# Last attention of a two-block model: the gates' product turned round, the block embedding added by VectorE, the masks moved into VectorE's row maximum

### What is the reference?

```python
def compress_blocks(t, blk_idx, pe, w1, b1, w2, b2):
    blocks = t[:, blk_idx] + pe[None, None, :, None, :]
    B_, n = blocks.shape[:2]
    flat = jnp.moveaxis(blocks, 3, 2).reshape(B_, n, N_KV, CMP_LEN * HEAD_DIM)
    return jax.nn.gelu(flat @ w1 + b1) @ w2 + b2

def cmp_attention(q, kc, vc, pos):
    s = jnp.einsum('blghd,bngd->bghln', q, kc)
    blk_end = jnp.arange(n_cmp) * CMP_STRIDE + CMP_LEN - 1
    mask = blk_end[None, :] <= pos[:, None]
    p = masked_softmax(s, mask)              # NEG = -1e30 outside the mask
    ...

def nsa_mixer(h, w_qg, w_o, kc, vc, ks, vs, kw, vw):
    proj = h @ w_qg
    q = proj[..., :ATT_WIDTH].reshape(B_, L, N_KV, HPG, HEAD_DIM) * (HEAD_DIM ** -0.5)
    gates = jax.nn.sigmoid(proj[..., ATT_WIDTH:g_end])      # 3 branches x 16 heads
    z = proj[..., g_end:]
    ...
    o = jnp.sum(gates * jax.nn.silu(z) * o_br, axis=2)
    return o.reshape(B_, L, ATT_WIDTH) @ w_o
```

### Which lines change?

The 48 gate columns become the stationary side and the 256 tokens the moving one; the result is copied to SBUF and turned by two transposes ahead of the sigmoid. VectorE adds the block embedding to copies of the key and value rows (one with the embedding's first 16 positions, one with its last 16), and the matmuls with the embedding columns go away. The compression is issued between tiles 11 and 15 of the key/value product. In each head the four matmuls that add the causal mask and the two that add the blocks' mask go away, and VectorE adds the masks in the instruction that takes the row maximum, written back in place. VectorE's loop over the first three groups is written out. The declarations of semaphores are left out below.

```diff
@@ -304,8 +304,9 @@
         nsa_at = r.at
         W1 = [r(CMP_L, P), H[:].rearrange("p a b -> p (a b)").rearrange("p (a b) -> p a b", b=P)]
         W2 = r(2, P)
-        GC = r(KV * NCMP)
-        b1e = r(2)
+        GC = r(2, KV * NCMP)
+        KB = SQ[:, 0:2 * KV, :]
+        gate_rows = sd[0:48, 0, :]
         r = Region(nsa_at)
         O = r(KT, T)
         Qg = r(HPG, T)
@@ -317,6 +318,7 @@
         PTc = r(2, P, parts=16)
         SZn = H[:, 0:6, :].rearrange("p (a b) c -> p a b c", a=2)
         ot = r(3, T)
+        mask = r(3, P)
         mx, sm, rc = r(6), r(6), r(6)
 
 
@@ -890,13 +892,45 @@
                 uses[b] += 4
             norm_sums("l1")
             meet(pe, met)
+            nb = KV * NCMP
+
+            def compress(b):
+
+                pe.wait_ge(s("w1_loaded"), 64)
+                pe.wait_ge(s("cmp_added"), b + 1)
+                for l in range(CMP_L):
+                    last = mm((WC, WD)[b][:, 0:nb], W1[b][:, l, :],
+                              (KVT[:, b * KV:(b + 1) * KV, l:l + 16 * (NCMP - 1) + 1:16] if l < 16 else
+                               KB[:, b * KV:(b + 1) * KV, l:l + 16 * (NCMP - 1) + 1:16]),
+                              start=(l == 0), stop=(l == CMP_L - 1))
+                last.then_inc(s("cmp_in_psum"), 1)
+
+            def compress_out(b):
+
+                pe.wait_ge(s("cmp_gelu"), b + 1)
+                mm((WC, WD)[b][:, 64:64 + nb], W2[:, b, :], GC[:, b, :], start=True, stop=True)\
+                    .then_inc(s("cmp2_in_psum"), 1)
+
             for c in range(24):
                 gemm_split("kv", c // 8, c % 8, c, banks[c % 4][:, 0:T], c % 4, uses[c % 4] + c // 4,
                            rows=KT if c == 0 else None)
+                if c == 11:
+                    compress(0)
+                if c == 12:
+                    compress(1)
+                    compress_out(0)
+                if c == 13:
+                    compress_out(1)
+                if c == 15:
+                    pe.wait_ge(s("kc_ready"), 2)
+                    for g in range(KV):
+                        last = nc.tensor.transpose(WA[0:NCMP, P * g:P * g + P], VCt[:, g, :], ident[:])
+                    last.then_inc(s("vc_in_psum"), 1)
             for b in range(4):
                 uses[b] += 6
 
             pe.wait_ge(s("kv_ready"), 6 * KV)
+            pe.wait_ge(s("vc_ready"), 1)
             for g in range(KV):
                 if g >= 2:
                     pe.wait_ge(s("vr_ready"), g - 1)
@@ -907,35 +941,16 @@
                                                    KVT[:, (3 + 2 * b) * KV + g, P * kt:P * kt + P], ident[:])
                 last.then_inc(s("vr_in_psum"), 1)
 
-            nb = KV * NCMP
-            pe.wait_ge(s("w1_loaded"), 64)
-            for b in range(2):
-                for l in range(CMP_L):
-                    mm(WC[:, 64 * b:64 * b + nb], W1[b][:, l, :],
-                       KVT[:, b * KV:(b + 1) * KV, l:l + 16 * (NCMP - 1) + 1:16],
-                       start=(l == 0), stop=(l == CMP_L - 1))
-                for l in range(CMP_L):
-                    last = mm(WC[:, 128 + b:129 + b], W1[b][:, l, :], V("cmp_pe")[:, CMP_L * b + l:CMP_L * b + l + 1],
-                              start=(l == 0), stop=(l == CMP_L - 1))
-                last.then_inc(s("w1b_used"), 1)
-            for b in range(2):
-                pe.wait_ge(s("cmp_gelu"), b + 1)
-                mm(WC[:, 192 + 64 * b:192 + 64 * b + nb], W2[:, b, :], GC, start=True, stop=True)\
-                    .then_inc(s("cmp2_in_psum"), 1)
-                pe.wait_ge(s("kc_ready"), b + 1)
-            pe.wait_ge(s("vr_ready"), KV)
-            for g in range(KV):
-                last = nc.tensor.transpose(WA[0:NCMP, P * g:P * g + P], VCt[:, g, :], ident[:])
-            last.then_inc(s("vc_in_psum"), 1)
-
             for k in range(KT):
                 pe.wait_ge(s("h_ready"), 2 * KT + k + 1)
+                for part in (Hhi, Hlo):
+                    last = mm(WD[0:48, 0:T], wg[:, k, :], part[:, k, :].bitcast(F32),
+                              start=(k == 0 and part is Hhi), stop=(k == KT - 1 and part is Hlo))
+            last.then_inc(s("gt_in_psum"), 1)
+            pe.wait_ge(s("gates_copied"), 1)
             for tt in range(2):
-                for k in range(KT):
-                    for part in (Hhi, Hlo):
-                        last = mm(WB[:, 64 * tt:64 * tt + 48], part[:, k, P * tt:P * tt + P].bitcast(F32), wg[:, k, :],
-                                  start=(k == 0 and part is Hhi), stop=(k == KT - 1 and part is Hlo))
-            last.then_inc(s("gt_in_psum"), 1)
+                last = nc.tensor.transpose(WB[:, 64 * tt:64 * tt + 48], gate_rows[:, P * tt:P * tt + P], ident[0:48, 0:48])
+            last.then_inc(s("gates_turned"), 1)
             meet(pe, met)
 
             for g in range(KV):
@@ -957,12 +972,10 @@
                             nk = P * (qt + 1)
                             out = (WA, WB)[br][:, P * qt:P * qt + nk]
                             mm(out, Qg[:, hh, P * qt:P * qt + P], KVT[:, (2 + 2 * br) * KV + g, 0:nk],
-                               start=True, stop=False)
-                            last = mm(out[:, P * qt:P * qt + P], ident16[:], causal16[:], start=False, stop=True)
+                               start=True, stop=True)
                     for qt in range(2):
                         out = WC[:, 16 * qt:16 * qt + NCMP]
-                        mm(out, Qg[:, hh, P * qt:P * qt + P], KC[:, g, :], start=True, stop=False)
-                        last = mm(out, ident[:], cmp_neg[:, qt, :], start=False, stop=True)
+                        last = mm(out, Qg[:, hh, P * qt:P * qt + P], KC[:, g, :], start=True, stop=True)
                     last.then_inc(s("sn_in_psum"), 1)
                     z_half(3 * hh, 1)
                     z_half(3 * hh + 1, 0)
@@ -1359,21 +1372,27 @@
                     late_product(act, "kv", c - 1)
                     A(KVT[:, c - 1, :], banks[(c - 1) % 4][:, 0:T], ACT.Copy).then_inc(bank_free[(c - 1) % 4], 1)
                     act.drain().then_inc(s("kv_ready"), 1)
+                if c in (13, 14):
+                    b = c - 13
+                    act.wait_ge(s("cmp_in_psum"), b + 1)
+                    A(GC[:, b, :], (WC, WD)[b][:, 0:KV * NCMP], ACT.Gelu_apprx_tanh, bias=V("cmp_b1")[:, b:b + 1])\
+                        .then_inc(s("cmp_gelu"), 1)
+                if c in (14, 15):
+                    b = c - 14
+                    act.wait_ge(s("cmp2_in_psum"), b + 1)
+                    A((KC, VCt)[b].rearrange("p a b -> p (a b)"), (WC, WD)[b][:, 64:64 + KV * NCMP],
+                      ACT.Identity, bias=V("cmp_b2")[:, b:b + 1])
+                    act.drain().then_inc(s("kc_ready"), 1)
+                if c == 17:
+                    act.wait_ge(s("vc_in_psum"), 1)
+                    A(VCr[0:NCMP].rearrange("p a b -> p (a b)"), WA[0:NCMP, :], ACT.Copy).then_inc(s("vc_ready"), 1)
             for g in range(KV):
                 act.wait_ge(s("vr_in_psum"), g + 1)
                 A(VR[:, g].rearrange("p a b c -> p (a b c)"), (WA, WB)[g % 2][:], ACT.Copy).then_inc(s("vr_ready"), 1)
             norm_high(4, mod[:, 144:160])
-            for b in range(2):
-                act.wait_ge(s("b1e_ready"), 1)
-                A(GC, WC[:, 64 * b:64 * b + KV * NCMP], ACT.Gelu_apprx_tanh, bias=b1e[:, b:b + 1])\
-                    .then_inc(s("cmp_gelu"), 1)
-                act.wait_ge(s("cmp2_in_psum"), b + 1)
-                A((KC, VCt)[b].rearrange("p a b -> p (a b)"), WC[:, 192 + 64 * b:192 + 64 * b + KV * NCMP],
-                  ACT.Identity, bias=V("cmp_b2")[:, b:b + 1])
-                act.drain().then_inc(s("kc_ready"), 1)
-            act.wait_ge(s("vc_in_psum"), 1)
-            A(VCr[0:NCMP].rearrange("p a b -> p (a b)"), WA[0:NCMP, :], ACT.Copy)
             act.wait_ge(s("gt_in_psum"), 1)
+            A(gate_rows, WD[0:48, 0:T], ACT.Copy).then_inc(s("gates_copied"), 1)
+            act.wait_ge(s("gates_turned"), 1)
             A(GT, WB[:, 0:128].rearrange("p (a b) -> p a b", a=2)[:, :, 0:48], ACT.Sigmoid)
             meet(act, met)
             def nsa_group(g, last=False):
@@ -2005,9 +2024,17 @@
             norm_low(x, gain[:, 3, :], mod[:, 176:192], KT)
             for c in range(1, 24):
                 low("kv", c % 8, c)
+                if c in (9, 10):
+                    b = c - 9
+                    dve.wait_ge(s("kv_ready"), KV * b + KV)
+                    rows_, with_pe = [t[:, KV * b:KV * b + KV, :].rearrange("p a (n l) -> p (a n) l", l=16) for t in (KVT, KB)]
+                    pe_lo, pe_hi = [V("cmp_pe")[:, CMP_L * b + at:CMP_L * b + at + 16].unsqueeze(1).broadcast_to([P, 64, 16])
+                                    for at in (0, 16)]
+                    v.tensor_tensor(with_pe, rows_, pe_hi, ALU.add)
+                    dve.drain()
+                    v.tensor_tensor(rows_, rows_, pe_lo, ALU.add).then_inc(s("cmp_added"), 1)
```

(26 more changed lines are left out.)

### Where does the old version spend its time?

One profiled execution on the slowest core, in us unless ns is written; L12 is line 12 of the kernel. 1 busy time (PEld: TensorE's weight loads), 2 busy tenths in 40 slices (PEclk: granted clock), 3 DMA queues, 4 the chain that ended last, 5 costly groups with the idle time before them and its releaser, 6 DMA issues. The chain is left out here.

```text
span 3725.2 us, 57259 instructions
## 1 busy us (share of the span) xinstructions
PE 3516.8 (94%) x21030; PEld 3122.6 (84%) x21030; DVE 2463.3 (66%) x4379; ACT 1339.2 (36%) x1999; POOL 384.9 (10%) x402
## 2 busy tenths in 40 slices
PE   3799998799999999999999997999899899999998
PEld 2588887679878999999999996666689899999998
DVE  7655556877366777777777777888726541655664
ACT  1233212213244444444444444211113441555553
POOL 0000203300000000000000000777600000000000
PEclk7899999999999999999999999999999996999999
DMA  9677645555666888788887883222256541455543
GB/s 390 262 306 305 242 170 185 207 168 194 251 248 233 299 296 298 286 297 297 290 297 291 294 298 141 91 90 90 79 181 260 209 170 35 172 188 187 188 168 129
DMA packets 123314, 817.72 MB, mean 220 GB/s; under 512 B 12848, under 2 KB 18224, under 8 KB 27184
## 3 DMA queue, kind: packets, MB, share of 16 engines
q1 hardware_dynamic: 105552, 760.26, 55.5%
q10 hardware_dynamic: 17632, 55.63, 3.9%
HBM read 791.65 MB, written 24.18 MB: 219 GB/s over the span
## 5 line engine op out<-in xcount | busy, mean ns | idle before, releaser
L518 PE MATMUL bank<-H,ring 128*128 128x256 f32 x3744 | 847.5, 385 | 39.8 <-ACT H L1051 17.6
L518 PEld LDWEIGHTS bank<-H,ring 128*128 128x128 f32 x3744 | 712.5, 193 | 162.8 <-issue 58.1
L1785 DVE TENSOR_TENSOR vlo<-ring,vhi 128x1024 fp32r<-128x1024 f32 x448 | 548.2, 1225 | 308.5 <-ACT vhi L1215 295.2
L1215 ACT ACTIVATE vhi<-ring 128x1024 fp32r<-128x1024 f32 x448 | 474.8, 1060 | 628.4 <-PE bank L588 350.9
L1481 DVE TENSOR_TENSOR wlo<-ring,whi 128x1024 fp32r<-128x1024 f32 x240 | 293.8, 1225 | 324.6 <-ACT whi L1022 318.4
L554 PE MATMUL bank<-Hhi,whi 128*128 128x256 f32 x1920 | 481.9, 288 | 17.3 <-DVE Hlo L1492 10.2
L555 PE MATMUL bank<-Hlo,whi 128*128 128x256 f32 x1920 | 475.1, 285 | 0.0
L581 PE MATMUL bank<-vhi,Ghi 128*128 128x512 f32 x1024 | 400.9, 391 | 0.0
L582 PE MATMUL bank<-vhi,Glo 128*128 128x512 f32 x1024 | 400.1, 391 | 0.0
L554 PEld LDWEIGHTS bank<-Hhi,whi 128*128 128x128 f32 x1920 | 371.3, 193 | 23.1 <-issue 16.9
L533 PE MATMUL bank<-Fhi,vhi 128*128 128x256 f32 x1536 | 372.9, 279 | 0.0
(11 more groups left out here) (409 smaller groups left out, 4643.9 us busy)
## 6 DMA issues: line engine op xcount, KB each, us to landing
ring<-in_peer_u SPq DMA_DIRECT2D x128, 1024.0 KB, 5.0
ring<-in_peer_v SPq DMA_DIRECT2D x128, 1024.0 KB, 4.9
arena<-in_w_mod SPq DMA_DIRECT2D x96, 1024.0 KB, 6.6
ring<-in_w_ada SPq DMA_DIRECT2D x72, 1024.0 KB, 6.7
ring<-in_w_qz SPq DMA_DIRECT2D x64, 1024.0 KB, 4.8
ring<-in_w_in SPq DMA_DIRECT2D x37, 1024.0 KB, 6.1
ring<-in_w_mod SPq DMA_DIRECT2D x32, 1024.0 KB, 5.1
ring<-in_ssm_in SPq DMA_DIRECT2D x32, 1024.0 KB, 4.9
```

The costliest lines, as they stand in the source:

```text
L518: last = mm(out, ring[:, pos % R, k, :], rhs[:, k, :], start=(k == 0), stop=(k == KT - 1))
L1215: A(vhi[:, half], v_half(pos, half), ACT.Copy).then_inc(s("vhi_ready"), 1)
L1785: v.tensor_tensor(vlo[:, half], v_half(pos, half), vhi[:, half].bitcast(F32), ALU.subtract)\
```

### How fast was the old version?

| what | value |
|---|---|
| time, median of 3 executions | 3714.18 us (3713.53 to 3722.58) |
| profiled execution | 3726.93 us, span 3725.2 us, mean granted clock 0.966 |
| TensorE matmuls busy | 3516.8 us, 94% of the span |
| TensorE weight loads busy | 3122.6 us, 84% |
| VectorE busy | 2463.3 us, 66% |
| ScalarE busy | 1339.2 us, 36% |
| GpSimd busy | 384.9 us, 10% |

### What did the forecast say?

TensorE was taken as the bound where the change acts. The stretch's 42 us (about 31 at the low clock) and the masks' 10.5 us sum to 41 to 53 us saved: 3667 us, range 3655 to 3682.

### Did it help?

The edit saved 1.3% of the run time.

The changed kernel takes 3667.35 us (median of 4, 3662.72 to 3671.24) against 3715.61 us for the kernel before (median of 4); the ratio is 0.9866, with a 95% interval of 0.9848 to 0.9885. That is 48.3 us less. The two profiled executions differ by 62 us (3725.2 against 3663.2 us of span), but 14.3 us of it had already appeared when the key/value product began, ahead of everything the change touches.

The account below looks back on a forecast made before the run.

Parts of the forecast that it names:

- The stretch would save 42 us at the full clock, or 31 at half: Between key/value product and first query product: 31.8 - 14 + 27.35 - 3 = 42 us saved, about 31 at low clock.
- The compression inside the key/value product: Two compression runs between key/value tiles: 14.2 us at the expected full clock, plus about 3 us of small products and waits.
- The norm: Norm feeding the gates, so far hidden: 16 steps of two 479 ns VectorE instructions, 15.3 us, some 14 of it showing.
- The 3 us that were taken off besides: Taken off the stretch's saving behind the gates' product; copy, turn and sigmoid were named at 2 us.
- Which clock the gates would get: Gates' product: 13.9 us at full clock, hidden under the norm; 28 at half, running some 11 us beyond it.
- The masks were to save 10.5 us: In the 16 heads: 64 f32 mask instructions save 7 us, 64 bf16 ones perhaps half that; VectorE has room.
- The other side: Short matmuls halve the clock inside the key/value product: some 70 us more, compression 14 more, near 3750 us; slower 0.03.

### Why was the prediction right, and where it was not?

Measured, the change saves 48.3 us, and 41.8 of them lie in the stretch between the key/value product and the first query product. The main cause is that TensorE's short matmuls there are gone or turned into long ones, and that the granted clock no longer falls to half beneath what is left. By parts: without the matmuls of the embedding columns alone the kernel before took 3682.73 us and its stretch was 31.0 us shorter (79.3 to 48.3), 23.8 of it the columns' own time and 6.6 the second run of the compression, which had been at half clock behind them; with the gates' product turned round as well it took 3673.94 us and the stretch was another 10.5 us shorter (37.8). What the changed kernel does beyond that in this stretch, the compression between the key/value tiles and the embedding added on VectorE, brings it to 37.5 (20.3 here and 17.25 in the key/value product), that is 0.3 us less.

The prediction's steps, one by one.

**The stretch would save 42 us at the full clock, or 31 at half.** It saved 41.8. The compression inside the key/value product was priced at 17.2 us and cost 17.25. The terms behind it are right in sum and wrong in kind. The norm, which used to lie beneath the compression and the embedding columns, was to show for 14 us, with the gates' product hidden under its steps. It is the other way round: TensorE waited 1.6 us for the norm's first step and then ran the gates' product at the product's own price, 14.03 us, while VectorE finished the norm some 3 us before the product's end. VectorE starts an instruction of the norm every 0.40 us, not every 0.479, since they overlap; a step takes it 0.79 us, and TensorE needs 0.87 for the four instructions that use it. The sum stayed whole because the product is about as long as what was to show of the norm, and that is luck. The 3 us that were taken off besides, 2 of them named, stand against that wait of 1.6 us and 1.7 us more behind the product.

**Which clock the gates would get was left open.** It was the full one, and the form of the product decides it. With the old form put back in the changed kernel (tokens stationary, 48 columns moving), behind the same 1.6 us wait, the full clock fell within about 2 us, the product took 26 us and the kernel 3678.96; with only the new form put into the kernel before, where the clock had been at 0.50 for over 30 us, it came back in 2 us and the product took 14.84 in place of 27.35. At a full clock the two forms would cost about the same, an estimate from the traces: 128 instructions of 0.111 us, as the short ones of the compression took, are 14.2 us, and 64 of 0.217 are 13.9. So the turn pays through the clock alone, less 1.7 us for the copy and the turn behind it. The Trainium skill says in "TensorE: Matmul & The Clock Gate", section "What's actually happening", that the clock is throttled by default and activity releases it. By that the dense form should raise it, and the trace agrees (0.50, then 1.00 two microseconds into the dense matmuls). Taken as busy time the same rule would have released it in the old form too, and there the measurement says otherwise: TensorE was busy for 17.99 of 18.00 us at a clock of 0.50.

**The compression was not counted as hidden in its new place.** Right: TensorE is the bound in both places, and with the compression left behind the key/value product the same work took 37.8 us where the changed kernel takes 37.5. The two runs cost 14.2 us in either place. What the prediction added, that the norm would now be waited for, cost 1.6 us and not 14, as said above.

**The masks were to save 10.5 us, since "VectorE takes the masks in, and has room".** This step failed: they save 4.7 us over 15 head distances (413.3 us before, 408.6 after, and 413.3 again with the mask matmuls put back alone). The matmuls' own part was sized well: with no masks at all the distance was 402.6 us, 10.7 less than before. But adding the masks on VectorE gives 6.0 us of that back. VectorE does have room on average, busy for about 60% of these stretches. What it has no room in is the chain of one head: low part, row maxima, exponentials, then the high part of the next weight tile on ScalarE, for which TensorE waits. In the kernel before, that high part was ready about 0.7 us ahead of TensorE. Then the scores became shorter, but the maxima can't start earlier for it, as VectorE is still busy with a low part: with no masks at all the high part came 0.05 us before TensorE loaded it. That used up the slack. And with the masks the maxima became longer, 1.92 us from the first of them to the exponentials against 1.52 without, now that six instructions add in place and each is followed by a read of its accumulator. These 0.40 us a head went straight into the time: TensorE's weight load waits 0.39 us in each head.

**The total.** At the full clock the steps add to 53 us and at half to 41; the stated 3667 us is 47 below the kernel before, the middle between the two. The clock came out full, which gives 5 us more than the middle, and the masks gave 5.8 us less than was said. The stated time was met to 0.4 us because these two cancel, and that is luck.

**The other side, a clock pulled down inside the key/value product,** did not appear: 64 short instructions between dense tiles ran at a clock of 1.00, and so did 128 in a row behind the product, with only the embedding columns left out of the kernel before (14.28 us).

### What carries over to other kernels?

Put the longer operand on the moving side of a small product when it stands alone on TensorE, even where the instruction times say that both forms cost the same: the old form ran into the half clock and the dense one climbed out of it. The copy and the turn that the dense form needs cost 1.7 us here, so count them against it. Before moving work "under" a large product, ask which engine is the bound there: if it is the same in both places, nothing is hidden. Then ask what the work was covering where it stood, and whether something else can cover it; here the norm slipped beneath the gates' product. And an engine's average room says nothing of its place in a chain: follow the chain of one iteration to the next thing the bound engine waits for, and count the slack there, also against the bound engine becoming faster.

### What did the runs show that was not expected?

- How fast the clock follows. Dense f32 matmuls of 256 columns brought it from 0.50 to 1.00 in 2 us, and the 48-column form lost it in about 2 us. Yet 128 compression instructions of 60 columns right behind a dense product kept it for all of their 14.28 us, while in the kernel before it had fallen some 14 us after that product's end, about 4 us into the one-column matmuls. With the embedding columns left out it fell about 3 us behind the compression, in the small products and waits ahead of the gates; in the old form the gates then stayed at half for all of their 27.41 us, and turned round they came back and took 15.13.
- VectorE's add with a row maximum runs as a custom operation with a separate accumulator read. Of 256 elements it takes 0.47 us with 0.14 for the read, overlapping, where the plain maximum takes 0.41; of 15 elements 0.24 us with 0.20. By the starts of the instructions in one head, the two small ones in place of one of 30 elements take 0.49 us up to the next instruction in place of 0.26, and the four large ones 1.22 in place of 1.06. So the small ones are more than half of the 0.40 us.
